# Two transformer blocks on one core: merge gates, queries' scale, gate products, fillers and the order of the turned probabilities changed

### Which function is being tuned?

```python
s = jnp.einsum('bqhd,bkhd->bhqk', qblk, k) * scale                 # latent attention (mla), 8 heads
p = jax.nn.softmax(s, axis=-1)
...
s_loc = jnp.einsum('brcqhd,brcwkhd->brchqwk', qg, kg) * NA_SCALE   # neighbourhood attention (na), 4 heads
s_loc = jnp.where(col_mask, s_loc + bias, NEG_INF)
...
g = jax.nn.sigmoid(h @ w_gate + b_gate)                            # merge gates: from h alone
g_a, g_b, g_c = jnp.split(g, 3, axis=-1)
m = g_a * (o_a @ w_br_mla) + g_b * (o_b @ w_br_na) + g_c * (o_c @ w_br_ft)
y = m @ w_out
...
x = x + g1 * y;  h = rmsnorm(x, norm2_g) * (1.0 + sc2) + sh2
hid = silu(h @ w_g[e]) * (h @ w_u[e]) * gate[e]                    # gate: the routing weights
x = x + g2 * (hid @ w_d[e])
```

### What was edited?

- Scale: the tables that the queries are multiplied by carry the latent attention's scale, and the neighbourhood queries are scaled as they are copied. The exponential's scale is 1, the reduce writes the negated maximum itself, and L1167 is gone.
- Merge gates: TensorE waits for the split attention outputs behind the gates of the first quarter, no longer ahead of them. The halves of the first gate chunk are cast and split in the first layer around the last output's split, in the second layer amid the items.
- Turned probabilities: in the second layer, the copies of an odd item stand between the exponentials of the two blocks of a later item.
- Gate products: the small products that sort the routing weights into units stand among the gathers of the extra units, in another bank, and the weights are applied to the first hidden rows later.
- Norms: `unread` multiplies blocks whose result nobody reads, two ahead of the later norms' spreads, three ahead of the second layer's first product.

```diff
@@ -342,7 +342,7 @@
             s["rank"] = results(1, [0])
             s["ind"] = results(2, [0, 1]) if l == 0 else []
             s["gs"] = [results(1, [2 + kb % 6])[0] for kb in range(KB)]
-            s["gsl"], s["row"] = results(1, [7]), results(1, [6])
+            s["gsl"], s["row"] = results(1, [3]), results(1, [6])
             s["gu"] = [results(1, [i % 2], chunk=True)[0] for i in range(n_it)]
             s["hdT"] = [results(1, [2 + i % 2])[0] for i in range(n_it)]
             s["Y"] = [results(2, [4, 5], chunk=True) for u in range(4 + n_ext)]
@@ -667,7 +667,7 @@
                 chunk_done(s0 + 2)
                 half_high(2 * s0 + 9)
                 for i, (b, was) in enumerate(L["naq"]):
-                    nc.scalar.copy(naq[:, i, 0:nq], bank[b][:, 0:nq]).then_inc(free[b], 1)
+                    nc.scalar.activation(naq[:, i, 0:nq], bank[b][:, 0:nq], ACT.Identity, scale=NA_SCALE).then_inc(free[b], 1)
 
                 act.wait_ge(latn_done, 3 * l + 2)
                 root(L["kvss"][0], T, KV_LORA)
@@ -733,16 +733,15 @@
                 n0 = 0 if l == 0 else len(plan[0]["items"])
                 o0 = 4 if l == 0 else 4 + len(plan[0]["items"]) // 2 + 2
 
-                def softmax(i):
+                def softmax(i, blocks=(0, 1)):
                     kind, h, q0, k0, nk = its[i]
-                    scale = MLA_SCALE if kind == "mla" else NA_SCALE
-
-                    for qb in range(2):
+
+                    for qb in blocks:
                         b, was = L["S"][i][qb]
 
                         act.wait_ge(max_done, 2 * (n0 + i) + qb + 1)
                         nc.scalar.activation(prob[:, i % 2, qb, 0:nk * P], bank[b][:, 0:nk * P], ACT.Exp,
-                                             bias=smx[:, i % 2, 2 + qb:3 + qb], scale=scale,
+                                             bias=smx[:, i % 2, 2 + qb:3 + qb], scale=1.0,
                                              accum_out=smx[:, i % 2, 4 + qb:5 + qb]).then_inc(free[b], 1)
 
                 def turned(i):
@@ -761,17 +760,28 @@
                 softmax(0)
                 softmax(1)
                 for i in range(len(its)):
-                    turned(i)
+                    if l == 0 or i % 2 == 0:
+                        turned(i)
                     if i >= 2 and i % 2 == 0:
                         out_high(i - 1)
-                    if i + 2 < len(its):
+                    if l == 1 and i % 2 == 0:
+                        if i + 2 < len(its):
+                            softmax(i + 2, (0,))
+                        turned(i + 1)
+                        if i + 2 < len(its):
+                            softmax(i + 2, (1,))
+                    elif i + 2 < len(its):
                         softmax(i + 2)
+                    if l == 1 and i in (3, 5):
+                        half_high(2 * s0 + 16 + i // 5)
                     if (l, i) in group_at:
                         mod_rows(group_at[l, i])
+                if l == 0:
+                    half_high(2 * s0 + 16)
+                out_high(len(its) - 1)
+                if l == 0:
+                    half_high(2 * s0 + 17)
                 preload(ACT.Sigmoid)
-                half_high(2 * s0 + 16)
-                out_high(len(its) - 1)
-                half_high(2 * s0 + 17)
                 high(s0 + 9)
                 s = s0 + N_IN + N_UP
                 for j in range(N_MERGE):
@@ -1161,11 +1169,9 @@
                         dve.wait_ge(full[b], nth(b, was))
                         if kind == "na" and q0 == 0:
                             dve.wait_ge(nab_in[l], 16)
-                            link(nc.vector.scalar_tensor_tensor(out=bank[b][:, 0:S_LAT], in0=nab[:, h, qb, :], scalar=1.0 / NA_SCALE,
-                                                                in1=bank[b][:, 0:S_LAT], op0=ALU.mult, op1=ALU.add))
-                        link(nc.vector.tensor_reduce(smx[:, i % 2, qb:qb + 1], bank[b][:, 0:nk * P], AX, ALU.max))
-                        nc.vector.tensor_scalar(smx[:, i % 2, 2 + qb:3 + qb], smx[:, i % 2, qb:qb + 1], -scale, None,
-                                                ALU.mult).then_inc(max_done, 1)
+                            link(nc.vector.tensor_tensor(bank[b][:, 0:S_LAT], bank[b][:, 0:S_LAT], nab[:, h, qb, :], ALU.add))
+                        nc.vector.tensor_reduce(smx[:, i % 2, 2 + qb:3 + qb], bank[b][:, 0:nk * P], AX, ALU.max, negate=True)\
+                          .then_inc(max_done, 1)
 
                 def normalise(i):
                     kind, h, q0, k0, nk = its[i]
@@ -1197,8 +1203,13 @@
                         maxima(i + 2)
                     if i >= 2 and i % 2 == 0:
                         out_low(i - 1)
-                low(s0 + 8)
+                    if l == 1 and i in (4, 6):
+                        half_low(2 * s0 + 16 + i // 5)
+                if l == 0:
+                    half_low(2 * s0 + 16)
                 out_low(len(its) - 1)
+                if l == 0:
+                    half_low(2 * s0 + 17)
                 low(s0 + 9)
                 dve.wait_ge(ada_mod, ada_upto[l])
                 coefficients(l, 1, 0, KB)
@@ -1493,6 +1504,9 @@
                     hs = step_halves(l, i)
                     if i == 1:
                         for kb in range(KB):
+                            if kb == n_unit:
+                                unit_gates()
+                                hidden(0)
                             b, was = L["gx"][kb]
                             dve.wait_ge(gxhi_done, KB * l + kb + 1)
                             unshifted(hx_lo, hx_hi, kb, b, n_ext * P).then_inc(free[b], 1)
@@ -1515,9 +1529,8 @@
                         rows_low((i - 2) // 4)
                     more(hs[1])
                     more(hs[2])
-                    if i == 0:
-                        unit_gates()
-                    hidden(i)
+                    if i > 0:
+                        hidden(i)
                     for g in hs[3:]:
                         more(g)
                     if 3 <= i < 3 + n_unit:
@@ -1585,9 +1598,16 @@
                                                stop=(part is parts[-1] and t == nt // P - 1))
                 ins.then_inc(sum_done, 1)
 
+            def unread(b, n):
+
+                for _ in range(n):
+                    nc.tensor.matmul(bank[b][:, 0:256], ident[:], x[:, 0, 0:256], start=True, stop=True)
+
             def norm_spread(res, n, nt):
 
                 claim(res[1])
+                if n > 0:
+                    unread(res[1][0], 2)
                 pe.wait_ge(spread_done, n + 1)
                 nc.tensor.matmul(bank[res[1][0]][:, 0:nt], ones[:], rinv[:, 0:nt], start=True, stop=True)\
                   .then_inc(spread_used, 1)
@@ -1671,6 +1691,8 @@
                     norm_spread(L["norm1"], l, T)
                 for res in L["qlat"] + L["kvlat"]:
                     claim(res)
+                if l > 0:
+                    unread(L["qlat"][0][0], 3)
 
                 def latent(kb):
 
@@ -1871,14 +1893,14 @@
                         values(i)
 
                 pe.wait_ge(ada_mod, ada_upto[l])
-                for b, was in L["fto"] + L["O"]:
-                    pe.wait_ge(free[b], was + 1)
                 s = s0 + N_IN + N_UP
                 for j in range(N_MERGE):
                     M = L["merge"][j]
                     for a in range(3):
                         feature_major(s, M["gate"][2 * a:2 * a + 2], nq)
                         s += 1
+                    for b, was in L["fto"] + L["O"]:
+                        pe.wait_ge(free[b], was + 1)
                     for half in range(2):
                         pe.wait_ge(lo_done, 2 * s + half + 1)
                         for c in range(2):
@@ -2126,24 +2148,23 @@
                         for t in range(nt):
                             ins = nc.tensor.matmul(bank[b][:, t * P:(t + 1) * P], ones[:], diag[:, t, :], start=True, stop=True)
                         ins.then_inc(full[b], 1)
-                        b, was = L["gsl"][0]
-                        claim((b, was))
+                        if ns == 2:
+                            slot_rows(1, 512, n_unit * P)
+                        bg, wasg = L["gsl"][0]
+                        claim((bg, wasg))
                         pe.wait_ge(g4_done, l + 1)
                         pe.wait_ge(permx_done, l + 1)
-                        for u_ in range(n_unit):
-                            for t in range(nt):
-                                ins = nc.tensor.matmul(bank[b][:, 8 * u_:8 * u_ + 8], perm[:, t, u_ * P:(u_ + 1) * P],
-                                                       g48[:, t, :], start=(t == 0), stop=(t == nt - 1))
-                        ins.then_inc(full[b], 1)
-                        if ns == 2:
-                            slot_rows(1, 512, n_unit * P)
-                        else:
-                            pe.wait_ge(permx_done, l + 1)
                         for kb in range(KB):
```

(8 more changed lines are left out.)

### What does the profiler show before the change?

One profiled execution on the slowest core, in us unless ns is written; L12 is line 12 of the kernel. 1 busy time (PEld: TensorE's weight loads), 2 busy tenths in 40 slices (PEclk: granted clock), 3 DMA queues, 4 the chain that ended last, 5 costly groups with the idle time before them and its releaser, 6 DMA issues.

```text
span 1295.9 us, 17781 instructions
## 1 busy us (share of the span) xinstructions
PE 1230.4 (95%) x6748; PEld 977.0 (75%) x6748; DVE 868.3 (67%) x1410; ACT 695.1 (54%) x1043; POOL 14.9 (1%) x28
## 2 busy tenths in 40 slices
PE   6999999899999999999999998899789998999997
PEld 4777555588888886888888887786489996888875
DVE  5644656333443647499998996757656567899986
ACT  4433554423333334488886784435545545788863
POOL 1100000000000000000000000000000000000000
PEclk9999999999999999999999999899899999999998
DMA  9621899622222210399998993331035532799981
GB/s 362 264 98 65 324 391 383 235 98 98 98 98 98 98 65 10 123 366 369 369 367 312 335 368 130 114 128 65 1 103 190 188 137 98 283 369 369 369 302 61
DMA packets 38563, 268.98 MB, mean 208 GB/s; under 512 B 4240, under 2 KB 5392, under 8 KB 6480
## 3 DMA queue, kind: packets, MB, share of 16 engines
q1 hardware_dynamic: 37520, 263.39, 54.6%
q0 software_dynamic: 960, 4.46, 0.9%
HBM read 266.78 MB, written 1.05 MB: 207 GB/s over the span
## 4 chain that ended last, share of the span: by engine, by line
PE 85%; DVE 8%; ACT 3%; DMA 2%; issue 1%; SPq 0%; DVEq 0%; ACTq 0%; PEldq 0%
PE bank L1556 22%; PE bank L1558 22%; PE bank L1557 22%; PE bank L2021 3%; PE bank L1636 3%; PE bank L1857 2%; DVE lo L922 2%; DMA raw<-weights 2%; PE bank L1839 2%; PE bank L1814 2%; DVE smx L1166 1%; PE bank L2116 1%; PE bank L1908 1%; PE bank L2117 1%; PE bank L1749 1%
## 5 line engine op out<-in xcount | busy, mean ns | idle before, releaser
L922 DVE TENSOR_TENSOR lo<-raw,w_hi 128x1024 fp32r<-128x1024 f32 x400 | 486.8, 1233 | 221.0 <-ACT w_hi L545 216.7
L545 ACT CAST w_hi<-raw 128x1024 fp32r<-128x1024 f32 x400 | 418.1, 1051 | 274.5 <-PE bank L1558 268.3
L1556 PE MATMUL bank<-h_hi,w_hi 128*128 128x512 f32 (+1 forms) x512 | 179.3, 350 | 12.6 <-DVE o_sp L1184 8.0
L1557 PE MATMUL bank<-h_lo,w_hi 128*128 128x512 f32 (+1 forms) x512 | 177.7, 347 | 0.0
L1558 PE MATMUL bank<-h_hi,lo 128*128 128x512 f32 (+1 forms) x512 | 177.6, 347 | 0.0
L1556 PE MATMUL bank<-w_hi,h_hi 128*128 128x512 f32 (+1 forms) x320 | 126.6, 396 | 0.3 <-DVE h_lo L1408 0.2
L1558 PE MATMUL bank<-w_hi,h_lo 128*128 128x512 f32 (+1 forms) x320 | 124.2, 388 | 0.0
L1557 PE MATMUL bank<-lo,h_hi 128*128 128x512 f32 (+1 forms) x320 | 124.1, 388 | 0.0
L1556 PEld LDWEIGHTS bank<-h_hi,w_hi 128*128 128x128 f32 x512 | 99.0, 193 | 30.6 <-issue 17.5
L1558 PEld LDWEIGHTS bank<-h_hi,lo 128*128 128x128 f32 x512 | 98.8, 193 | 11.7
L1557 PEld LDWEIGHTS bank<-h_lo,w_hi 128*128 128x128 f32 x512 | 98.9, 193 | 11.2
(11 more groups left out here) (261 smaller groups left out, 1991.9 us busy)
## 6 DMA issues: line engine op xcount, KB each, us to landing
raw<-weights SPq DMA_DIRECT2D x248, 1024.0 KB, 5.0
x<-tokens SPq DMA_DIRECT2D x4, 512.0 KB, 6.6
nab<-na_bias POOLq DMA_DIRECT2D x2, 1024.0 KB, 9.2
rp<-rope POOLq DMA_DIRECT2D x2, 512.0 KB, 4.2
ft<-dft POOLq DMA_DIRECT2D x2, 512.0 KB, 5.3
out<-x SPq DMA_DIRECT2D x4, 256.0 KB, 2.5
fd<-dft POOLq DMA_DIRECT2D x2, 128.0 KB, 5.9
vec<-vectors SPq DMA_DIRECT2D x1, 176.0 KB, 2.2
```

What stands on the lines that cost most here:

```text
L545: nc.scalar.copy(w_hi[:, g % N_HI, :], raw[:, ring_slot[c], o:o + HALF]).then_inc(hi_done, 1)
L922: nc.vector.tensor_tensor(lo[:, ring_slot[c], o:o + HALF], raw[:, ring_slot[c], o:o + HALF], w_hi[:, g % N_HI, :].bitcast(F32), ALU.subtra ...
L1556: nc.tensor.matmul(o, l_hi, r_hi, start=start, stop=False)
L1557: nc.tensor.matmul(o, l_hi, r_lo, start=False, stop=False)
```

### How long did it take before?

| what | value |
|---|---|
| time, median of 3 (lowest, highest) | 1297.76 us (1297.61, 1303.72) |
| profiled execution, its own time | 1297.62 us |
| its span | 1295.9 us |
| TensorE matmuls busy | 1230.4 us (95%) |
| VectorE busy, ScalarE busy | 868.3 us (67%), 695.1 us (54%) |
| chain that ended last: TensorE, VectorE, ScalarE, DMA | 85%, 8%, 3%, 2% |

### What happened to the run time?

Change in run time: -1.3%.

The kernel takes 1283.95 us (median of four executions, 1282.01 to 1285.65), where the kernel before took 1300.07 us beside it. The ratio is 0.987 with a 95% interval of 0.9844 to 0.9895, so it is 1.3% faster. The profiled execution has a span of 1283.0 us, against 1295.9 us.

The account below looks back on a forecast made before the run. TensorE was taken to bound the kernel, holding 85% of the chain that ended last, so only its waits could give time. Gains in gates, attention, boundary and gate products, less the halves' cost, summed to about 16 us: 1282 us, between 1274 and 1291.

Parts of the forecast that it names:

- Gates: Step from attention to merge, both layers: gates need not wait for the last split output; 6.5 us plus 3 us.
- the waits: Attention to merge: TensorE's 8.0 us of waits for the last split output, once in each layer; 6.5 us to gain.
- products at the slow clock: Behind those waits: some 15 products no longer run at the slow clock, 0.43 us against 0.23 us each; 3 us.
- The halves amid the items: Second layer's attention: the two halves of the gate chunk moved in there take some back, say 1.5 us.
- The second layer's attention: Rounds through three engines lose the maximum's scaling (0.17 us) and 0.78 us before the copies; about five rounds give 4.5 us.
- The first layer's attention: Held by TensorE and the modulation weights, so the same cut gives at most 1 us.
- The layer boundary: Unread products lie in waits (3.6 us for the first normalised blocks); if they hold the clock, some 2 us return.
- The gate products: Small gate products interleaved among the gathers may give 1 us.
- The way to a slower kernel: Casts, low parts and unread products on the chain, clock falling, hidden rows waiting at the experts: about 1305 us; slower, 0.03.

Follow-up runs that it names:

- the attention's part alone: Kernel before plus scale in the tables, negated maximum from the reduce, and turned probabilities copied between two exponentials: 1301.43 us, ratio 1.0002.

### Why was the prediction right?

The forecast was 1282 us between 1274 and 1291, from 1297.76 us before and a sum of 16 us. Measured were 1283.95 us against 1300.07 us, 16.1 us by the medians, and 1.05% to 1.56% by the ratio's interval.

The main cause is the merge gates' start. TensorE waited 8.0 us in all, once in each layer, for an attention output that the gates don't need. With this part alone the kernel took 1290.72 us against 1300.94 us, 10.2 us less (ratio 0.9921, 0.9899 to 0.9944). With it taken out of the whole change, the ratio rose from 0.987 to 0.9949. So from either side it is worth 0.8%, more than half of the gain.

That the total met the sum so closely is in part luck. At the same granted clock, 0.979, the change is worth some 11 us: 1294.59 to 1296.54 us before (three executions), 1284.72 and 1285.65 us after. The other 5 us come with a higher clock: the kernel after ran at 0.979 to 0.983 in its four executions, the kernel before at 0.965 to 0.980 in the 33 beside the experiments. The sum counted on some clock in the gates and at the boundary; in which stages it came back differs from execution to execution.

- **Gates, 9.5 us forecast, 10.2 us measured by the medians.** At the same granted clock it is less: about 7 us for this part alone (1289.83 and 1290.44 us against 1296.12 to 1298.25 us at 0.978) and about 6 us when it is taken out of the whole change (1288.59 to 1292.45 us against 1284.72 and 1285.65 us at 0.979), still more than half of the 11 us. 6.5 us were for the waits: 8.0 us became 1.5 us in the whole change. The step from the last product with the values to the first gate fell from 5.62 to 2.25 us in the first layer. 3 us were for products at the slow clock: the second layer's merge lost 1.3 us. In the first layer the first 24 gate products took 7.02 us before and 5.56 us in the whole change, but 7.50 us with this part alone, where the clock had fallen again, so that half of the term does not come in each execution.
- **The halves amid the items, 1.5 us of cost forecast.** They cost 0.1 us or less: 54.01 us from the second layer's first scores to its last values with the gates' part alone, 53.96 us before.
- **The second layer's attention, 4.5 us forecast.** The mechanism was right: shorter rounds. With this part alone the stretch from the first scores to the first gate fell by 4.7 us, from 59.41 to 54.75 us (6.3 us up to the last product with the values, because a slow product moved behind that mark). The order of the copies did most of it: put back alone, the stage up to the last values went from 48.40 to 52.36 us. What the forecast left out is the clock. With the attention's part alone the kernel took 1301.43 us against 1300.94 us (ratio 1.0002, 0.9966 to 1.0038), no gain, and its granted clock had a median of 0.968 over the executions, against 0.973 for the kernel before. In its profiled execution TensorE ran longer at the lower clock level, 1.2 GHz in place of 2.4 GHz, and most of that lies ahead of the stage that gained: 3.1 us more in the first layer's merge and 4.2 us more in the first experts' step. At the same clock the gain is there: alone, 1293.61 and 1295.88 us against 1300.38 to 1301.25 us at 0.973 to 0.974; on top of the gates' part, 1285.67 to 1286.34 us against 1289.83 and 1290.44 us at 0.978. Why the clock was lower in more executions stays open.
- **The first layer's attention, at most 1 us forecast.** 112.14 us from first scores to last values became 111.03 us.
- **The layer boundary, 2 us forecast.** With the unread products the second layer's first product ran at full clock in all three profiled kernels that have them, without them in none of five, as forecast. The stage takes 79.15 to 80.27 us with them, 81.48 to 81.59 us in four kernels without and 80.04 us in a fifth, so they save from nothing to 2 us there, and they cost 0.5 us behind the last layer. Without them the kernel took 1286.17 us, with a ratio of 0.9898 (0.9855 to 0.9941): the total did not settle it.
- **The gate products, 1 us forecast without a mechanism.** With the clock up, the stage from the ranks to the first hidden rows takes 52.75 to 52.79 us with the products among the gathers, and 51.96 to 52.00 us with them in a row, so 0.8 us are lost. But behind the row the clock fell in two of four profiled kernels, and the stage took 55.12 and 59.36 us there. The 55.12 us are the kernel before, so its profile had this loss in it. With the products among the gathers, the clock held in all four profiled kernels. Two of four against none of four, one execution each, suggests that the order holds the clock, and does not prove it. The change without the gates' part, which has the products among the gathers, was 0.5% faster than the attention's part alone, with intervals that just meet and the unread products in the same difference.

The way to a slower kernel that the forecast named, casts and unread products on the chain and the clock falling as before, did not come: the moved casts cost 0.1 us or less, and the clock fell less.

The Trainium skill ("TensorE: Matmul & The Clock Gate", Part 1) says that the clock's default is the throttled level and that activity releases it, and that the same kernel can show a different number of slow products from run to run. The second is borne out by the executions of the kernel before: they went from 1296.35 us at a granted clock of 0.978 to 1312.35 us at 0.965.

### What carries over to other kernels?

Look behind each wait of the busiest engine for work in its program that doesn't need what it waits for, and move the wait behind that work; here this was worth more than half of the gain. A stage that gets shorter is not yet a faster median: read the granted clock in all stages, ahead of it too, and compare executions at the same clock. End a stage where a slow product can't slip across its mark, or read two stages together. Where the stretch behind a row of products of few columns shows the slow clock, try them among wide ones, even at a small cost (0.8 us here).

### What did the runs show of the hardware that was not expected?

TensorE's granted clock had a mean of 0.52 of full, almost all of it the lower level (1.2 GHz), in a stretch of 10 us in which the engine counted as busy throughout: 28 products of 8 columns with 128x128 weights stood ahead of it, 3.27 us long. Behind the same row it held in two other kernels. With four such products behind each wide gather the clock held in all four profiled kernels. The gathers in the whole change (start us, us, engine, line, operation, out<-in, shape, xcount):

```profile
518.74 0.61 PE L2164 MATMUL bank<-g,perm 128*128 128x8 f32 x4
519.20 0.94 PE L2043 MATMUL bank<-perm,htok_hi 128*128 128x384 f32 x4
```

Writing the maximum negated costs the reduce nothing: the groups of the second layer's attention give 688 ns for it before and 689 ns after, while the separate scaling took 154 ns. The reduce of the kernel after over that stretch (line, engine, operation, out<-in, shape, xcount, busy us, mean ns, idle before):

```profile
L1173 DVE TENSOR_REDUCE smx<-bank 128x1 f32<-128x512 f32 x24 | 16.3, 689 | 2.7 <-PE bank L1836 2.2
```
